# Attention over all keys: the maps run four steps ahead of the A heads

## What was changed

The step of the loop that is n for the A heads is m = n + 4 for everything that concerns C maps. The loop runs from n = -4 to n = 69, as many turns as before (74). In steps -4 to -1 only maps 0 to 3 are worked, in 0 to 59 head n and map n + 4, in 60 to 63 only heads. `tail_a(n)` now waits for map n+3 to be read and `rest_c(m)` for head m-4. The tables of the two splits are changed with it: ScalarE does all eight pieces in step 65, VectorE one piece in step 67 and six in step 69, after the norm.

```diff
-    END = NS + 10
+    LEAD, END = 4, NS + 6
@@ the turns of the ring
-    for n in range(END):
+    for n in range(-LEAD, END):
+        m = n + LEAD
         turns += [("TA", n - 1, 0), ("TA", n - 1, 1)] if 0 <= n - 1 < NS else []
-        turns += [("TC", key_c(n), 1), ("TC", key_c(n), 0)] if key_c(n) is not None else []
+        turns += [("TC", key_c(m), 1), ("TC", key_c(m), 0)] if key_c(m) is not None else []
...
@@ tensor
             def tail_a(n):
-                if n:
-                    e.wait_ge(maxC, n)
+                e.wait_ge(maxC, min(n + LEAD, NS))
                 scores_a(n, HEADK, NK).then_inc(sA_done, 1)
...
             def rest_c(n):
-                e.wait_ge(maxA, n + 1)
+                if n >= LEAD:
+                    e.wait_ge(maxA, n - LEAD + 1)
                 scores_c(n, 0, MID).then_inc(sC_done, 1)
...
-            for n in range(END):
-                scoring, turning, k = n < NS, 0 <= n - 1 < NS, key_c(n)
+            for n in range(-LEAD, END):
+                m = n + LEAD
+                scoring, mapping, turning, k = 0 <= n < NS, m < NS, 0 <= n - 1 < NS, key_c(m)
...
-                if scoring:
-                    main_c(n)
+                if mapping:
+                    main_c(m)
...
-                if unit_at(n, PV_C) is not None:
-                    values_c(unit_at(n, PV_C), 0)
+                if unit_at(m, PV_C) is not None:
+                    values_c(unit_at(m, PV_C), 0)
...
@@ vector, gpsimd and scalar: the same change of n to m for all that concerns C
...
@@ OutLoads
-        for k in {2: range(2), 3: range(2, KD)}.get(n, ()):
+        for k in {1: range(KD)}.get(n, ()):
             self.split_hi(e, k)
...
-        for k in {3: range(2), 4: range(2, 3), 7: range(3, 5), 9: range(5, KD - 1)}.get(n, ()):
+        for k in {3: range(1), 5: range(1, KD - 1)}.get(n, ()):
             self.split_lo(e, k)
```

More of the change, by code:

```diff
@@ L2202, in gain_c @@
                 e.tensor_tensor(yC[:, v % 2], sq[:, :, :], c.gsub[:, :].unsqueeze(1).broadcast_to([P, 4, HD]), ALU.mult).then_inc(nrm_done, 1)
-            for n in range(END):
-                k = key_c(n)
+            for n in range(-LEAD, END):
+                m = n + LEAD
+                k = key_c(m)
                 if unit_at(n, O_A) is not None:
                     invert_a(unit_at(n, O_A))
[L2208 to L2214, removed]
+                if unit_at(m, O_C) is not None:
+                    invert_c(unit_at(m, O_C))
+                if octet_at(m, 15) is not None:
+                    squares_c(octet_at(m, 15))
+                if octet_at(m, 17) is not None:
+                    norm_c(octet_at(m, 17))
+                if 0 <= n < NS:
                     max_a(n)
[L2216 to L2219, removed]
+                if octet_at(m, 15) is not None:
+                    sums_c(octet_at(m, 15))
+                if octet_at(m, 17) is not None:
+                    gain_c(octet_at(m, 17))
                 if k is not None:
@@ L2223, in _ @@
                     finish_a(unit_at(n, O_A))
[L2224 to L2227, removed]
+                if m < NS:
+                    max_c(m)
+                if unit_at(m, O_C) is not None:
+                    finish_c(unit_at(m, O_C))
                 if 0 <= n - 1 < NS:
@@ L2262, in stats @@
                 e.tensor_tensor(rc[:, :], msc[:, :], c.minus_half[:, 0:4], ALU.pow).then_inc(pow_done, 1)
[L2264 to L2268, removed]
+            for m in range(LEAD + END):
+                if octet_at(m, 15) is not None:
+                    stats(octet_at(m, 15))
+                if m % 2 == 1 and m // 2 < NC:
+                    combine(m // 2)
         @block.scalar
@@ L2318, in oT_c @@
                 e.copy(oTC[:, :], bank("PVC", u, 0)[:, 0]).then_inc(oTC_done, 1)
-            for n in range(END):
-                if n < NS:
+            for n in range(-LEAD, END):
+                m = n + LEAD
+                if 0 <= n < NS:
                     exp_a(n)
[L2323 to L2326, removed]
+                if key_c(m) is not None:
+                    pc_out(key_c(m))
+                if m < NS:
+                    exp_c(m)
                 if unit_at(n, PV_A) is not None:
                     oT_a(unit_at(n, PV_A))
-                if unit_at(n, PV_C) is not None:
-                    oT_c(unit_at(n, PV_C))
-                if n < NS:
+                if unit_at(m, PV_C) is not None:
+                    oT_c(unit_at(m, PV_C))
+                if 0 <= n < NS:
                     for g in range(2):
```

18 lines of the change are left out of this document (9 added, 9 removed).

## The program it belongs to

```
# A heads: 8 query heads of 64, 2 key/value heads
s = einsum(q, k) * 64**-0.5 ; o = softmax(s) @ v
# C heads: 4 heads, each with two score maps of width 32
s1 = einsum(q[..., 0, :], k[..., 0, :]) * scale
s2 = einsum(q[..., 1, :], k[..., 1, :]) * scale
a  = softmax(s1) - lam * softmax(s2)
o  = rms_norm(a @ v, g_sub) * (1 - lam_init)
```

## Baseline

| | us |
|---|---|
| median of 3 runs | 3468.13 |
| lowest, highest | 3466.59, 3468.73 |
| the profiled execution, its own time | 3467.95 |
| its span in the trace | 3466.2 |
| first phase at hand, first matmul to first of the next phase | 455.69 to 846.15 |
| second phase at hand, the same | 2230.11 to 2620.93 |

### One profiled run, no edit

One profiled execution on the slowest core, in us unless ns is written; L12 is line 12 of the kernel. 1 busy time (PEld: TensorE's weight loads), 2 busy tenths in 40 slices (PEclk: granted clock), 3 DMA queues, 4 the chain that ended last, 5 costly groups with the idle time before them and its releaser, 6 DMA issues. The chain is left out here.

```text
span 3466.2 us, 49339 instructions
## 1 busy us (share of the span) xinstructions
PE 3196.7 (92%) x17984; PEld 2570.2 (74%) x17984; DVE 2153.5 (62%) x3280; ACT 1324.7 (38%) x2059; POOL 1122.3 (32%) x1153
## 2 busy tenths in 40 slices
PE   6989789998979999999999698899998789999997
PEld 4877357776868888888887487777776578888885
DVE  4654468886544444444445765578875677777777
ACT  3432356674431211122212343466663333333332
POOL 1433335553110000000000243355551455566653
PEclk9999889999989999999999899999999899999998
DMA  6556720003321111111112554200014211111112
GB/s 234 193 191 243 281 93 32 26 30 115 122 68 42 36 36 42 37 36 36 36 43 73 205 195 163 74 33 32 22 42 149 79 52 46 54 51 54 51 54 116
DMA packets 190500, 304.90 MB, mean 88 GB/s; under 512 B 14503, under 2 KB 140463, under 8 KB 179079
## 3 DMA queue, kind: packets, MB, share of 16 engines
q1 hardware_dynamic: 188229, 302.04, 25.2%
q10 hardware_dynamic: 2113, 0.77, 0.1%
HBM read 234.58 MB, written 68.19 MB: 87 GB/s over the span
## 5 line engine op out<-in xcount | busy, mean ns | idle before, releaser
L132 PE MATMUL ff_dn<-ff_d_lo,ff_a_hi 128*128 128x512 f32 x792 | 317.2, 400 | 23.0 <-DVE h_acc L3543 9.8
L134 PE MATMUL ff_dn<-ff_d_hi,ff_a_hi 128*128 128x512 f32 x792 | 310.4, 392 | 0.0
L133 PE MATMUL ff_dn<-ff_d_hi,ff_a_lo 128*128 128x512 f32 x792 | 310.3, 392 | 0.0
L2814 POOL TENSOR_TENSOR ff_ms<-ff_ss,c_eps 128x1 f32<-128x1 f32 x10 | 10.1, 1009 | 911.3 <-ACT ff_t_gate L2923 911.3
L2960 DVE TENSOR_TENSOR ff_acc<-ff_dn,ff_acc 128x512 f32<-128x512 f32 x220 | 150.5, 688 | 175.4 <-PE ff_dn L134 175.2
L3543 DVE TENSOR_TENSOR h_acc<-ff_dn,h_acc 128x512 f32<-128x512 f32 x336 | 224.8, 688 | 3.8 <-PE ff_dn L134 0.6
L2032 PE MATMUL al_ring<-c_ident,al_prA 128*128 128x128 f32 x1280 | 207.9, 277 | 17.5 <-ACT al_oTC L2318 17.5
L132 PEld LDWEIGHTS ff_dn<-ff_d_lo,ff_a_hi 128*128 128x128 f32 x792 | 149.2, 188 | 80.8 <-issue 27.6
L2121 DVE TENSOR_SCALAR_CACHE_REDUCE al_prA<-al_S 128x1280 f32<-128x1280 f32 x128 | 189.6, 1481 | 29.8 <-PE al_S L1995 29.8
L2279 ACT ACTIVATE al_prA<-al_prA,al_nmA 128x1280 f32<-128x1280 f32 x128 | 174.8, 1365 | 84.6 <-DVE al_prA L2121 84.6
L132 PE MATMUL ff_z_gate<-h_hT,up_u_hi 128*128 128x512 f32 (+1 forms) x528 | 188.1, 356 | 8.6 <-DVEq L2929 8.6
(11 more groups left out here) (398 smaller groups left out, 8767.3 us busy)
## 6 DMA issues: line engine op xcount, KB each, us to landing
ac_m_wm<-in_w_mod_dram SPq DMA_DIRECT2D x24, 1024.0 KB, 9.0
up_u_raw<-in_w_up_dram SPq DMA_DIRECT2D x44, 512.0 KB, 3.9
ff_d_raw<-in_w_down_dram SPq DMA_DIRECT2D x44, 512.0 KB, 3.3
hT_d<-fr_hs SPq DMA_DIRECT2D x20, 1024.0 KB, 5.2
st_hs<-hT_d SPq DMA_DIRECT2D x20, 1024.0 KB, 6.7
kv_m_wm<-in_w_mod_dram SPq DMA_DIRECT2D x16, 1024.0 KB, 6.1
q_d<-fr_qs SPq DMA_DIRECT2D x18, 512.0 KB, 3.0
q_d<-fr_qs SPq DMA_DIRECT2D x36, 256.0 KB, 3.0
```

Source lines behind the costliest of these rows:

```text
L132: e.matmul(out, w[0], x[1], start=start, stop=False)
L133: e.matmul(out, w[1], x[0], start=False, stop=False)
L134: return e.matmul(out, w[0], x[0], start=False, stop=stop)
L2814: e.tensor_tensor(ms[:, t:t + 1], ss[:, t:t + 1], c.eps[:, 0:1], ALU.add).then_inc(pow_done, 1)
```

## Timing with the edit

New time over old: 1.0029, so close to no change.

The changed kernel took 3478.65 us (median of 9 runs, 3475.83 to 3482.18), the kernel before 3468.73 beside it (9 runs, 3466.59 to 3470.95): 9.9 us slower, ratio 1.0029 (95% interval 1.0021 to 1.0038). The forecast was 3482.4 us, in a range of 3471 to 3491, and slower by over 0.2% with a chance of 0.79. The profiled execution's own time was 3475.83, its span 3474.0.

The account below looks back on a forecast made before the run. TensorE was taken to bound the long middle, but not the edges. Phases of 396.1 us (5.6 slower) and 399.6 us (8.8 slower) added 14.4 to 3467.95, giving 3482.4 us, range 3471 to 3491.

Parts of the forecast that it names:

- (a): Rival, phase start: first steps with heads also run at the low 1.2 GHz clock; 3488.5 us, chance 0.14.
- (b): Rival, phase start: the clock already rises within the maps alone; 3480 us, chance 0.09.
- (c): Rival, behind the last A values: not slower, splits lie beside other work, 7.7 us more won per phase; 3467, chance 0.13.
- (d): Rival, middle: shorter because C work comes from four steps further ahead; 3463 us, chance 0.07.
- (e): Rival, whole change: the order of work isn't as the text says; no time or chance given.
- Start, 27.7 and 31.2: First matmul to head 3's maximum, 27.7 us; second phase adds 3.5 us waiting for C queries, 31.2.
- Middle, 324.1: Head 3's to head 59's maximum: TensorE's stretch carried over whole from the kernel before, 324.1 us.
- Heads alone, 20.1: Head 59's to head 63's maximum: four steps summed as 5.0 + 4.1 + 6.95 + 4.1, 20.1 us.
- step 61: Among the heads alone, the step with score pass, turns and A values: 6.95 us.
- Head 63 to the end of the values, 10.5: Head 63's maximum to the end of the last A values: 10.5 us, was 12.9.
- Behind them, 13.7: Last A values to next phase: six VectorE subtractions after norm and gain, then 1.75 us barrier; 13.7, was 17.4.
- The end of 5.5 us: Behind the A values: norm and gain end at 5.5 us if both GpSimd operations wait for the one subtraction; 5.0 taken.

Follow-up runs that it names:

- E1: Changed kernel with the four-step lead in the first layer only, second layer without lead and with its old splits: 3470.1 us, ratio 1.0009 to the kernel before.
- E3: Changed kernel with the second layer's C queries loaded early, at the end of the phase of the keys: 3472.4 us, ratio 1.0016 to the kernel before.
- E4: Changed kernel with the first half of w_out loaded at head 59, cast and subtracted earlier: 3465.7 us, ratio 0.9997 to the kernel before.
- E5: Changed kernel with three added matmuls, results unread, in each step with a map alone: 3479.6 us, ratio 1.0034 to the kernel before.
- E2: Kernel before, no lead, with w_out split as late as in the changed kernel: 3468.5 us, ratio 1.0006 to the kernel before.
- E6: Kernel before, no lead, with the splits of w_out pulled forward: 3463.1 us, ratio 0.9989 to the kernel before.
- E10: Kernel before, no lead, with early splits of w_out and the second layer's C queries loaded early: 3461.2 us, ratio 0.9985 to the kernel before.
- E8: Changed kernel with both the second layer's C queries and the first half of w_out loaded early: 3463.4 us, ratio 0.9990 to the kernel before.
- E7: Changed kernel with a lead of two steps instead of four: 3485.1 us, ratio 1.0054 to the kernel before.
- E11: Lead of two steps, with C values, way back and norm two steps later: 3472.8 us, ratio 1.0020 to the kernel before.
- E12: Changed kernel plus both early loads, last norm ahead of the last A values, added matmuls in maps alone and the gap before pair 0's turns: 3466.4 us.

## Looking back

### Why the forecast held

**Mechanism.** The kernel is slower, by the ends of the phases, with the middle nearly unchanged: E1 shows that the price is each phase's own, E3 that the second pays for its load, E4 that the end is VectorE's row. All rivals of the forecast are out. The clock neither stayed low through the first steps with heads (a) nor rose in the maps alone (b); the subtractions did end the phase (c); the middle was 323.3 (d); and the order was as told (e). Rival (c) had "some 2" us for a store, for which no row stood. The last two stores took 6.2 and 3.5 us to land, and ended 8 us or more behind the A values, so these rows leave less to win than (c) gave.

**Signs.** Two of the prediction's own signs did not come out as written. Head 3's maximum was to come 27 to 29 us after the first matmul and came at 25.8. And heads alone were not to take over 5 us without values, but head 61's maximum came 6.82 behind head 60's (below).

**Start, 27.7 and 31.2: measured 25.8 and 29.6.** This is the mis-sized term, 1.9 and 1.6 us. The pitch (3.03), GpSimd's time (6.5) and heads 1 to 3 (8.78, forecast 8.8) were right. Too long were the first map of the first phase (1.17 us to its maximum, I had 1.48; in the second phase it took 1.47) and above all head 0 to head 1: 4.37, I had 6.0 with turns, copies and scores at 1.2 GHz. The granted clock was 0.50 to 467 and 1.00 from 470 on: it rose within step 0, behind the first head's scores (464.69 to 467.27, all at the low clock) and within the turns of pair 0, so that these took 0.94 us for six (1.50 at the low clock in E5), and head 1's scores ran at 2.4 GHz. I had both at 1.2 GHz. The Trainium skill says in TensorE: Matmul & The Clock Gate, What's actually happening, that activity releases the throttle; the case agrees, from both sides: thin maps left it at 0.50, the same maps with added matmuls raised it (E5).

**Middle, 324.1: 323.3.** I carried it over whole, and 0.8 us were not in it. They lie in one place: head 9's maximum came 5.39 us behind head 8's before, and head 5's 4.67 behind head 4's now, while all later distances agree within 0.1. Before, the way back of the first A unit stood in step 7, and in step 8 TensorE waited for a bank:

```profile
497.51 0.52 PE L2032 MATMUL al_ring<-c_ident,al_prA 128*128 128x128 f32 x3 [0.59 <-ACT al_oTC L2318]
```

In step 3 of the changed kernel no A unit is ready for its way back, and the turns of step 4 follow without a wait. That the one brought on the other is argued from the rows.

**Heads alone, 20.1: 20.13.** The sum was right and two parts were not: 4.97, 6.82, 4.39 and 3.95 us between maxima against 5.0, 4.1, 6.95 and 4.1. (The pass, turns and values named for step 61 add up to at most 6.7, so 6.95 holds some 0.3 that no term names; from score to score TensorE took 7.0.) Head 61's maximum came 2.7 us late, since VectorE's row has a multiply of the norm in front of it, which I had left out:

```profile
812.63 3.02 DVE L2198 TENSOR_TENSOR al_sq<-al_oc,al_rc 128x256 f32<-128x256 f32 x1
812.46 2.90 POOL L2257 TENSOR_TENSOR al_prC<-al_prC,al_second 128x1280 f32<-128x1280 f32 x1
813.51 4.54 PE L2051 MATMUL al_ring<-al_ptA,keys_v 128*64 128x256 f32 x40
```

It took 3.02 us beside GpSimd's combination, 0.43 at the phase's end. TensorE ran the A values meanwhile, so head 62 came where it would have come anyway. TensorE is busy for 19.2 of the 20.1 us: it bounds the heads alone too.

**Head 63 to the end of the values, 10.5: 11.0. Behind them, 13.7: 13.5.** The values took their 4.54; the 0.5 lies ahead of them. Norm and gain ended 4.9 behind the values (5.0). GpSimd's power took 1.99 beside the one subtraction, 1.02 elsewhere in this trace, and its addition, which came just ahead of the subtraction, 0.20 as elsewhere. The Trainium skill says in GPSIMD Engine Reference, Key points, that the two engines share SBUF interfaces and contend when VectorE reads two SBUF inputs; for the power the rows agree. The end of 5.5 us that I had worked out for this rule did not come, as only one of the two operations lay beside the subtraction. VectorE's six subtractions took 6.89 (7.05). The weights that I had called hidden, "the last narrowly", were 0.37 us late for the seventh cast, off the path.

**Sum.** 393.7 and 397.5 against 396.1 and 399.6: 9.9 for 14.4. Of the 4.5 us too much 3.5 are the start and 1.6 the middle; head 63 to the end of the values takes 0.5 a phase back.

**What was argued only.** That of 3.3 us a phase 1.7 are the splits (E2) and the rest the start against the drain is arithmetic from segments. Why the clock needed step 0 to rise is not settled. First phases with the same start and no lead differ by up to 0.6 us to head 7 (35.4 to 36.0); the clock rises at different places in them, and that was not tested apart.

### What to carry to other kernels

The lead of one chain over the other moved TensorE's idle time here and removed none (28.5 us in the first phase before, 31.4 after). Its price came back only when loads and splits were moved into the gaps, and the same kind of move without a lead gave as much or more: E6 and E10, without it, have ratios of 0.9989 and 0.9985, E8 with it 0.9990. No run shows a gain by the lead itself. Choose a lead that keeps the heavy operations of both chains apart, modulo their period (E7 against E11). And before speeding up a start, find its longest chain: here it runs through GpSimd, so that a faster clock in maps 2 and 3 gave nothing.

### What the runs showed of the hardware

With added matmuls the granted clock was at 1.00 in the stretch from 461 to 464 (E5), without them only from 470 on. In E5 TensorE was idle from 466.8 to 469.0, and the stretch from 470 to 473 had 0.59; with 2.0 us of matmuls in that gap it stayed at 1.00 (E12). A VectorE multiply of 128x256 took 0.43 us alone and 3.02 beside a GpSimd operation on 128x1280. Four loads of 1 MB took 11.6 us in the median to land, and the last was there 16.6 us after the first issue at 824.76; in between the DMAs moved 310 to 446 GB/s. So weights asked for with the last head came 0.37 us late for the seventh cast; with half of them asked for at 805.55 (E4) no cast waited.
